# A two-layer hybrid trunk on 8 cores: load order, engine of the turned-tile copies, pool order and layer norm order changed together

**Profile.** How to read it: one execution, slowest core, us unless ns; L and a number is a source line. 1 busy time by engine, 2 the same in 40 slices (tenths; PEclk the granted TensorE clock), 3 DMA queues, 4 the chain that set the end, 5 groups by cost and what they waited for, 6 DMA issues and landing times.

```text
span 1647.8 us, 24323 instructions; the slowest of 8 cores (1626.7 to 1647.8 us)
## 1 busy us (share of the span) xinstructions
PE 1400.7 (85%) x7248; PEld 677.3 (41%) x7248; DVE 811.1 (49%) x1207; ACT 796.6 (48%) x1493; POOL 578.8 (35%) x439
## 2 busy tenths in 40 slices
PE   2799985999899999779988869989768889997797
PEld 1344433444344434345543435544323435553233
DVE  1366475422224647568875707632464417542543
ACT  3825525877333363377766731224447721234433
POOL 0164001545553600111004415532735605533626
PEclk9999999999999999899999989989979999998899
DMA  6823105221783230401227596882139796962137
GB/s 178 152 48 70 27 1 111 97 84 61 231 242 49 29 48 1 75 5 59 73 98 223 177 186 137 195 182 80 26 72 280 255 206 155 205 138 58 26 117 267
DMA packets 128990, 194.67 MB, mean 118 GB/s; under 512 B 12528, under 2 KB 92160, under 8 KB 128640
## 3 DMA queue, kind: packets, MB, share of 16 engines
q1 hardware_dynamic: 94128, 156.76, 32.0%
q0 software_dynamic: 34736, 36.35, 15.2%
HBM read 164.40 MB, written 48.23 MB: 129 GB/s over the span
## 4 chain that ended last, share of the span: by engine, by line
PE 52%; DVE 15%; DMA 10%; ACT 9%; issue 8%; SPq 3%; POOL 2%; DVEq 1%; ACTq 0%; POOLq 0%
PE psd L1013 8%; PE psf L1630 6%; PE psd L1630 5%; PE psd L1740 4%; PE psd L1194 4%; PE psf L1013 4%; DVE hT L606 4%; DMA wr<-o_w_in 4%; DVE Y L580 3%; DMA R<-out 2%; PE psd L1726 2%; PE psd L1178 2%; PE psd L1713 2%; ACT hb L1221 2%; PE psd L1676 2%
## 5 line engine op out<-in xcount | busy, mean ns | idle before, releaser
L1013 PE MATMUL psd<-hT,wr 128*128 128x512 bf16 x848 | 199.0, 380 | 4.7 <-DVE Y L505 2.5
L1630 PE MATMUL psd<-hT,wr 128*128 128x512 bf16 x512 | 124.6, 387 | 19.3 <-DMA wr<-o_w_in 18.1
L1178 PE MATMUL psd<-R,Vt 128*128 128x512 bf16 (+1 forms) x320 | 112.6, 352 | 24.1 <-ACT R L1356 20.5
L1356 ACT ACTIVATE R<-psd 128x512 bf16<-128x512 f32 (+3 forms) x214 | 111.6, 537 | 37.4 <-PE psd L1158 19.7
L1630 PE MATMUL psf<-hT,wr 128*128 128x512 bf16 x512 | 125.5, 389 | 1.7 <-DVE gbT L1858 1.7
L1013 PEld LDWEIGHTS psd<-hT,wr 128*128 128x128 bf16 x848 | 82.6, 98 | 103.7 <-issue 7.6
L964 POOL TENSOR_TENSOR gaT<-Y,gaT 128x512 bf16<-128x512 f32 x32 | 38.1, 1191 | 243.8 <-DVE Y L797 243.8
L396 POOL TENSOR_TENSOR Y<-Y 128x1024 f32<-128x1024 f32 x32 | 82.7, 2587 | 109.7 <-DVE Y L390 99.5
L376 ACT ACTIVATE qkT<-psd 128x1024 bf16<-128x1024 f32 x64 | 65.5, 1024 | 108.5 <-PE psd L1740 55.1
L1179 PE MATMUL psd<-R,onesb 128*128 128x512 bf16 (+1 forms) x320 | 112.5, 352 | 0.0
L935 POOL TENSOR_TENSOR qkT<-Y 32x512 bf16<-32x512 f32 x64 | 80.5, 1259 | 83.8 <-DVE Y L492 83.6
(11 more groups left out here) (231 smaller groups left out, 2982.1 us busy)
## 6 DMA issues: line engine op xcount, KB each, us to landing
out<-Y SPq DMA_DIRECT2D x32, 512.0 KB, 4.3
out<-qkT SPq DMA_DIRECT2D x32, 512.0 KB, 4.4
Y<-x SPq DMA_DIRECT2D x26, 512.0 KB, 7.0
wr<-e_w_in POOLq DMA_DIRECT2D x12, 1024.0 KB, 11.6
xb<-x SPq DMA_DIRECT2D x22, 512.0 KB, 3.7
wr<-o_w_in POOLq DMA_DIRECT2D x10, 1024.0 KB, 18.7
R<-cw_scratch SPq DMA_DIRECT2D x32, 320.0 KB, 6.0
Y<-blob_scratch SPq DMA_DIRECT2D x32, 320.0 KB, 4.8
```

The costliest lines, as they stand in the source:

```text
L1013: ins = e.matmul(psf[4 + n % 3][:], lhsT=w[:, k, m * 128:(m + 1) * 128], rhs=hT[:, k, c * 512:(c + 1) * 512], start=(k == 0), stop=(k == 7))
L1178: e.matmul(psf[2 + hq % 2][:, off:512], lhsT=Vt[:, kt, h * 128:(h + 1) * 128], rhs=PT[n % 3][:, off:512], start=(kt == 0), stop=last)
L1356: e.activation(out=PT[n % 3][:, off:512], in_=(psf[0], psf[1], psf[6])[n % 3][:, off:512], func=AF.Exp, scale=scale).then_inc(a_p, 1)
L1630: ins = e.matmul(bank[:], lhsT=w[:, k, m * 128:(m + 1) * 128], rhs=hT[:, k, c * 512:(c + 1) * 512], start=(k == 0), stop=(k == 7))
```

**Starting point.**

| what | us |
|---|---|
| measured, median of 3 runs (1647.9 to 1650.59) | 1649.56 |
| the profiled execution | 1649.32 |
| its span, on core 7, the slowest (cores: 1626.7 to 1647.8) | 1647.8 |
| PE busy | 1400.7 (85%) |
| DVE busy | 811.1 (49%) |
| ACT busy | 796.6 (48%) |
| POOL busy | 578.8 (35%) |
| PE's wait at line 993 (turning layer 0 tiles) for the scaled tile `hb` | 17.6 |
| PE's wait at line 1676 (convolution) for `cw_scratch` loads, 2 times | 11.5 |
| PE's wait at line 1178 (attention) for ACT, 40 times | 20.5 |
| mean granted TensorE clock of core 7 (1 is full speed) | 0.957 |

**Reference program.**

```python
# x (16, 2048, 1024) f32; D = 1024
def rms_norm(x, g): return x * rsqrt(mean(x*x, -1) + EPS) * g
# layer 0
h = rms_norm(x, pre_norm_g[0])
q, k, v, ga, pu, gb = split(h @ e_w_in, 6 x 512)        # (1024, 3072)
att  = moba_attention(rope(q), rope(k), v) * silu(ga)   # 4 heads of 128, blocks of 256, top 3 + own
pool = multiscale_pool(pu) * silu(gb)                   # 4 groups of 128 channels, windows 2, 4, 8, 16:
                                                        # (window mean - u) @ pool_w[g] * pool_scale
x = x + rms_norm(concat(att, pool) @ e_w_out, post_norm_g[0])
# layer 1
h = rms_norm(x, pre_norm_g[1])
su, gc, ca, cb, gd = split(h @ o_w_in, 5 x 512)
y = s5_ssm(su)                                          # diagonal complex scan, 32 groups of 16 x 64 states
ya, yb = split(y @ glu_w + glu_b)
ssm = ya * sigmoid(yb) * silu(gc)
g = ca * sigmoid(cb); c = depthwise_conv(g, 31 taps)
n = (c - mean(c)) * rsqrt(var(c) + EPS) * ln_g + ln_b
conv = (silu(n) @ pw) * silu(gd)
x = x + rms_norm(concat(ssm, conv) @ o_w_out, post_norm_g[1])
```

**Patch.** Nothing is computed that was not computed before. Eight things are changed:

1. The first weight matrix "v" is loaded before the input tiles from the third on: the queue of the input tiles waits for it. PE turns tile 0 before it waits for the weights.
2. VectorE instead of ScalarE copies the turned tiles of the first row to `hT`, and those of both preludes to layer 1 (in layer 0's second output, and in layer 1's first). In attention of the first row the turn and its copy lag one head group behind, and ScalarE's statistics for it move from the first to the third step of a group.
3. The pool runs by chunks of 512 rows, in each the groups 3, 2, 1, 0, in place of group by group; the 16 columns carried from chunk to chunk have buffers of their own.
4. The last pool matmul moves behind the first two score products of attention, and attention waits for the last gate only at its second head group.
5. The layer 1 matrices "cb" and "ca" are loaded in four column pieces each, alternating, and PE waits for each piece where it needs it.
6. The 16 pairs of convolution matrices have four buffers instead of three; the fourth lies in `gt`, which is loaded again after every convolution.
7. Layer norm's Ln and Exp on ScalarE move from before the first GLU sigmoid to before the fifth; the first normalise product moves from GLU step 0 to step 5.
8. The pointwise product uses three PSUM banks instead of two, and its gates begin two normalise steps earlier.

```diff
@@ -214,24 +215,38 @@
...
+order = [(0, k, b) for b in range(NB) for k in W] + [(1, k, b) for b in range(NB) for k in W1]
+def loads_to(layer, name, b):
+    j = order.index((layer, name, b))
+    return j, len([i for i in range(j % 3, j, 3) if order[i][1] not in ("cb", "ca")])
 def wtile(name, b):
-    return wr[(8 * b + W.index(name)) % 3]
+    return wr[order.index((0, name, b)) % 3]
 def w_ready(e, name, b):
-    j = 8 * b + W.index(name)
-    e.wait_ge(w_ld[j % 3], 16 * (j // 3 + 1))
+    j, n = loads_to(0, name, b)
+    e.wait_ge(w_ld[j % 3], 16 * (n + 1))
 def w1tile(name, b):
-    return wr[(16 + 9 * b + W1.index(name)) % 3]
+    return wr[order.index((1, name, b)) % 3]
 def w1_ready(e, name, b):
-    j = 16 + 9 * b + W1.index(name)
-    e.wait_ge(w_ld[j % 3], 16 * (j // 3 + 1))
+    j, n = loads_to(1, name, b)
+    e.wait_ge(w_ld[j % 3], 16 * (n + 1))
+def load_halves(e, b):
+    for m in range(4):
+        for name, col in (("cb", 3), ("ca", 2)):
+            e.dma_start(out=w1tile(name, b)[:, :, m * 128:(m + 1) * 128],
+                        in_=o_w_in[:, col * 512 + m * 128:col * 512 + (m + 1) * 128].rearrange("(k p) n -> p k n", p=128)).then_inc(h_ld[m], 16)
...
-    cols = {"su": 0, "gc": 1, "ca": 2, "cb": 3, "gd": 4}
-    j = 16 + 9 * b + W1.index(name)
+    cols = {"su": 0, "gc": 1, "gd": 4}
+    j = order.index((1, name, b))
...
@@ -289,7 +304,7 @@
...
         e.wait_ge(*((l_mm, 80) if j else (p_gtr, 8)))
-    e.activation(out=hT[:, :, tt * 128:(tt + 1) * 128], in_=psb[:, :].rearrange("p (k t) -> p k t", k=8), func=AF.Copy).then_inc(y_ht, 1)
+    e.tensor_copy(out=hT[:, :, tt * 128:(tt + 1) * 128], in_=psb[:, :].rearrange("p (k t) -> p k t", k=8)).then_inc(y_ht, 1)
...
@@ -451,6 +463,9 @@
...
+    pool_at = [(3 - q % 4, q // 4) for q in range(16)]
+    halo = Y[:, 3648:3712].rearrange("p (g t) -> p g t", g=4)
...
@@ -482,6 +497,11 @@
...
             e.scalar_tensor_tensor(out=hb[tt % 2], in0=xs[i], scalar=nst[:, 4 * tt + 2:4 * tt + 3], in1=gt[:], op0=ALU.mult, op1=ALU.mult).then_inc(n_hb, 1)
+        def turn(call, tt):
+            e.wait_ge(n_tr, 16 * call + tt + 1)
+            e.tensor_copy(out=hT[:, :, tt * 128:(tt + 1) * 128], in_=psb[:, :].rearrange("p (k t) -> p k t", k=8)).then_inc(n_ht, 1)
...
@@ -556,21 +576,26 @@
...
             def gate(q):
-                g, c = q // 4, q % 4
+                g, c = pool_at[q]
...
             e.wait_ge(a_mr, b + 1)
-            e.memset(ub[0][:, 0:16], 0.0).then_inc(i_halo, 1)
             for q in range(16):
-                g, c = q // 4, q % 4
+                g, c = pool_at[q]
...
                     gate(q - 1)
-                u, un, mi, w = ub[q % 2], ub[(q + 1) % 2], mt[q % 2], (2, 4, 8, 16)[g]
+                u, mi, w = ub[q % 2], mt[q % 2], (2, 4, 8, 16)[g]
+                if c:
+                    e.wait_ge(i_halo, 32 * b + 2 * q - 6)
+                    e.tensor_copy(out=u[:, 0:16], in_=halo[:, g, :]).then_inc(i_halo, 1)
+                else:
+                    e.memset(u[:, 0:16], 0.0).then_inc(i_halo, 1)
                 e.wait_ge(i_act, 64 * b + 32 + 2 * q + 1)
-                e.wait_ge(i_halo, 16 * b + q + 1)
+                e.wait_ge(i_halo, 32 * b + 2 * q + 1)
...
@@ -580,11 +605,7 @@
...
                     src = lev[lv % 2]
-                if q < 15:
-                    if (q + 1) % 4 == 0:
-                        e.memset(un[:, 0:16], 0.0).then_inc(i_halo, 1)
-                    else:
-                        e.tensor_copy(out=un[:, 0:16], in_=u[:, 512:528]).then_inc(i_halo, 1)
+                e.tensor_copy(out=halo[:, g, :], in_=u[:, 512:528]).then_inc(i_halo, 1)
...
@@ -795,12 +816,12 @@
...
                 e.tensor_tensor(out=ot, in0=psf[2 + hq % 2][:], in1=rinv, op=ALU.mult).then_inc(a_ot, 1)
-                if b == 0:
-                    e.wait_ge(n_tr, 16 + hq + 1)
-                    e.tensor_copy(out=hT[:, :, hq * 128:(hq + 1) * 128], in_=psb[:, :].rearrange("p (k t) -> p k t", k=8)).then_inc(n_ht, 1)
+                if b == 0 and hq:
+                    turn(1, hq - 1)
...
                     setup_dve(hq)
+            if b == 0:
+                turn(1, 15)
...
@@ -809,16 +830,25 @@
...
                 out_scale(e, b, tt)
-                if b == 1 and tt >= 1:
-                    l1_scale(e, 0, tt - 1)
+                if b == 1:
+                    if tt >= 3:
+                        l1_ht(e, 0, tt - 3)
+                    if tt >= 1:
+                        l1_scale(e, 0, tt - 1)
             if b == 1:
+                l1_ht(e, 0, 13)
                 l1_scale(e, 0, 15)
+                l1_ht(e, 0, 14)
+                l1_ht(e, 0, 15)
...
             scale_rows(0, tt)
+            if tt:
+                turn(0, tt - 1)
+        turn(0, 15)
...
@@ -841,7 +871,10 @@
...
         for tt in range(16):
-            if tt >= 6:
+            if tt == 2:
+                w_ready(e, "v", 0)
+            elif tt >= 6:
...
@@ -1062,15 +1095,16 @@
...
         def project(b):
-            w_ready(e, "v", b)
...
                 tr(0, 0)
+                w_ready(e, "v", b)
...
             else:
+                w_ready(e, "v", b)
...
@@ -1162,7 +1196,8 @@
...
             scores(1)
-            e.wait_ge(i_gb, 16 * (b + 1))
+            poolmm(b, 15)
+            e.wait_ge(i_gb, 16 * b + 15)
...
@@ -1175,10 +1210,14 @@
...
                     e.wait_ge(a_ot, 16 * b + hq - 1)
+                elif kt == 0 and hq == 1:
+                    e.wait_ge(i_gb, 16 * (b + 1))
...
                 e.matmul(psf[4 + hq % 2][:, off:512], lhsT=onesb[:], rhs=PT[n % 3][:, off:512], start=(kt == 0), stop=last).then_inc(a_pv, 1)
-                if last and b == 0:
-                    tr(1, hq)
+                if last and b == 0 and hq:
+                    tr(1, hq - 1)
+            if b == 0:
+                tr(1, 15)
...
@@ -1239,11 +1274,8 @@
...
                         stats(0, 1)
-                        turn(0, 0)
...
                         stats(0, q + 2)
-                    if q + 1 < 16:
-                        turn(0, q + 1)
...
@@ -1348,14 +1381,14 @@
...
                 off = max(0, kt * 128 - qc * 512)
-                if kt == 0 and b == 0:
-                    stats(1, hq)
...
                     hq_sum(hq - 1)
+                elif kt == 2 and b == 0:
+                    stats(1, hq)
...
@@ -1367,13 +1400,11 @@
...
                         l1_stats(e, 0, tt - 1)
-                    if tt >= 3:
-                        l1_ht(e, 0, tt - 3)
...
                 l1_stats(e, 0, 15)
-                su_evict_rest(e, 0, 13)
+                su_evict_rest(e, 0)
...
@@ -1391,7 +1422,7 @@
...
     GU = r8.bf("GU", 32, 260)
-    cw = [r8.bf("cw", 2, 640) for i in range(3)]
+    cw = [r8.bf("cw", 2, 640) for i in range(3)] + [gt[:, 0:640].bitcast(BF16).rearrange("p (c n) -> p c n", c=2)]
...
@@ -1464,11 +1495,11 @@
...
-            if p >= 3:
-                e.wait_ge(c_cv, 16 * b + p - 2)
+            if p >= 4:
+                e.wait_ge(c_cv, 16 * b + p - 3)
...
                 e.wait_ge(c_cv, 16 * b)
-            e.dma_start(out=cw[p % 3], in_=cw_d[2 * p:2 * p + 2].rearrange("c p n -> p c n")).then_inc(cw_ld[p % 3], 16)
+            e.dma_start(out=cw[p % 4], in_=cw_d[2 * p:2 * p + 2].rearrange("c p n -> p c n")).then_inc(cw_ld[p % 4], 16)
...
@@ -1518,10 +1550,10 @@
...
             all_stored(e, 1 + b)
-            if b == 0:
-                e.wait_ge(o_tm, 32)
-                e.dma_start(out=gt[:], in_=post_g[1:2, :].partition_broadcast(128)).then_inc(z_g, 16)
+            e.wait_ge(o_tm, 16 * (b + 2))
             mix(b)
+            e.wait_ge(c_cv, 16 * (b + 1))
+            e.dma_start(out=gt[:], in_=post_g[1:2, :].partition_broadcast(128)).then_inc(z_g, 16)
...
@@ -1566,8 +1598,7 @@
...
         e.wait_ge(o_mm, 32)
-        loadl1(e, "cb", 0)
-        loadl1(e, "ca", 0)
+        load_halves(e, 0)
...
@@ -1634,14 +1664,13 @@
...
                 e.wait_ge(l_su, 16 * (b + 1))
-                if j == 0:
-                    w1_ready(e, "cb", b)
-                    w1_ready(e, "ca", b)
...
             if s < 16:
+                if s % 4 == 0 and j == 0:
+                    e.wait_ge(h_ld[s // 4], 32 * (b + 1))
...
@@ -1707,10 +1736,10 @@
...
                 e.wait_ge(c_sn, 16 * b + 4 * (c + 1))
-            if n >= 2:
-                e.wait_ge(c_gd, 16 * b + n - 1)
+            if n >= 3:
+                e.wait_ge(c_gd, 16 * b + n - 2)
             for ct in range(4):
-                ins = e.matmul(psf[3 + n % 2][:], lhsT=w1tile("pw", b)[:, ct, mt * 128:(mt + 1) * 128], rhs=c16[:, ct, c * 512:(c + 1) * 512],
+                ins = e.matmul(psf[2 + n % 3][:], lhsT=w1tile("pw", b)[:, ct, mt * 128:(mt + 1) * 128], rhs=c16[:, ct, c * 512:(c + 1) * 512],
...
@@ -1820,12 +1849,14 @@
...
             means(b, 3)
-            e.wait_ge(c_dv, 8 * (b + 1))
-            e.activation(out=m2, in_=m2, func=AF.Ln, bias=EPS).then_inc(c_rs, 1)
-            e.wait_ge(c_rs, 2 * b + 1)
```

(74 more changed lines are left out.)

**Forecast.** TensorE was taken as the bound (busy 1400.7 of 1647.8 us). Terms of 10 + 14 + 14 + 10 + 3 + 8 + 10 = 69 us, less 14 us, gave 55 us: 1595 us, range 1570 to 1620.

**After the run.** Change in run time: -2.6%.

The changed kernel takes 1606.43 us (median of 4 runs, 1604.0 to 1609.71) against 1649.89 us before (median of 4 runs), a ratio of 0.974 with a 95% interval of 0.9718 to 0.9761: 43 us faster. The forecast was 1595 us, in a range of 1570 to 1620. In some executions the cores of one die had a lower granted clock and took longer; the ratios leave these out.

What follows compares the result with a forecast made beforehand.

Steps and rivals of the forecast that it cites:

- Start: Kernel start: first weights in front land at some 15 us, copies leave ScalarE; 10 us back of TensorE's 25.9 us stand.
- Copies of turned tiles on VectorE: Preludes to layer 1: VectorE's 1 us copy beside two 1.28 us scalings replaces ScalarE's; 14 us back of 24.1 us waits.
- Matrices in pieces: Layer 1 matrices "cb" and "ca": loading in pieces removes most of 18.1 us of TensorE waits, 14 us.
- The forecast's way to a slower kernel: Layer 1 loads: slow narrow pieces delay slots by 20 us a row, 30 us new waits elsewhere; about 1665 us.
- Fourth convolution buffer: Layer 1 convolution: a fourth matrix buffer takes 4 of 11.5 us of TensorE's waits.
- Pool: Layer 0 pool: new order gives little, but work before each row's last matmul hides its wait; 10 us for both rows.
- Layer norm: Layer 1 GLU: Ln, Exp and table loads stop the sigmoids four steps later, most of the wait moves; 3 us in all.
- gates and third bank: Layer 1 pointwise product: earlier gates and a third PSUM bank take half of 16.1 us of waits, 8 us.
- 14 us taken back for transfers and clock: Whole kernel: 14 us deducted from the gains for transfers that meet others and a denser TensorE's throttled clock.
- Attention: Attention of layer 0: the changed turns take 6 of 17.6 us of TensorE's waits.

**Why the prediction came out as it did.**

The main cause of the 43 us: TensorE hardly stands for transfers in layer 1 any more. With all loads of layer 1 put back (two matrices whole, three convolution buffers instead of four, the gain vector read at the head of the layer) the changed kernel took 1634.01 us and not 1606.43, a price of 25.2 us by ratios (24 us by stage lengths). With the two matrices whole and nothing else put back it was 3.8 us (6.4 by stages), so most of it, some 18 to 21 us, is the fourth buffer with the later gain vector. In the slots of row 1, at whose head no gain vector is read in either kernel, the buffer is worth 8 us.

The direction was forecast and the time lies in the range, 11 us above the 1595. The single terms were off in both directions:

- **Start, 10 us expected.** With only the order of the loads put back the kernel was 5.4 us slower (ratio; 5.2 by the stages). The weights came at 17.1 instead of 25.9 us, but the third tile was late, and the copy of the second stood behind it in VectorE's program: the V products took 56.7 us and not 49.8. The copies on VectorE, the other half of this term, gave nothing.
- **Copies of turned tiles on VectorE, 14 us expected.** This step failed. With the copies of both preludes to layer 1 back on ScalarE the kernel took 2.3 us less, within the noise. The copy itself was cheap (0.68 us, 1 us assumed); wrong was to add it to the other products of VectorE at 1.28 us each. In the prelude of row 1 the copy moved the scaling of a tile behind the start of GpSimd's residual add, and the scaling grew from 1.28 to 3.13 us; in the prelude of row 0 it had taken a median of 2.7 us in one of its groups already. And the copy stands in VectorE's program behind a product that waits for ScalarE: 20.1 of the 27.4 us that TensorE waits for copies on the slowest core are such waits, 9.0 us on the core with the fewest. The whole wait was 24.1 us before. No run kept the copies on VectorE and the scaling short, so the share of either reason is open.
- **Matrices in pieces, 14 us expected.** 3.8 us by ratio, 6.4 us by stages. The wait it was read from (18.1 us) was right, but the stand in front of row 0's slots was only 5.1 us when the matrices alone were put back, where the same row had waited 9.7 us (median of the cores) before. Something else in the change had shortened it; what, is open. The forecast's way to a slower kernel, narrow pieces that load slowly, did not occur: TensorE waits for none of them.
- **Fourth convolution buffer, 4 of 11.5 us expected.** The term was mis-sized most, to the other side: with the gain vector's place it is worth 17.5 us by stages. All but 0.7 us of the wait went on the slowest core, though 3.0 us for the scan's matrices came new. What the term had left out is the clock behind a wait: with the matrices whole in both kernels, three buffers in place of four brought 4.8 and 5.1 us of waits into the slots of the two rows, and 2.0 and 3.0 us more of TensorE's own work. From before to after, with the stand for the matrices in front gone too, TensorE's own work in the slots of row 1 fell from 158.5 to 153.3 us, with the granted clock going from 0.97 to 1.00.
- **Pool, 10 us expected.** Nothing came of it. That the order would not average the units was right, since each unit's sums start only behind the matmul of the one before. But the carried columns are now copied in front of the sums, 0.16 us and the gap to the next, which raised the four-level units' wait from 1.62 to 1.90 us and put 0.3 us on units that had none, and a row now begins with a four-level unit, for which TensorE waits 2.7 us where the first unit cost 0.3. Without the last matmul the waits for the sums of row 0 went from 9.9 to 14.0 us. The last matmul's wait fell from 5.1 to 2.1 us in row 0, and in row 1 only to 4.7. Pool and attention together are 3.7 and 3.6 us longer. No run took the pool's part back alone; this is read from the two traces.
- **Layer norm 3 us, gates and third bank 8 us expected, 11 together.** 13.7 us by ratio with all of it put back, of which the GLU is 4.7 us of stages and the pointwise product 7.0. This reading held, also that the stand moves to step 4: it is 3.4 us there, on ScalarE's two table loads of 1.28 and two passes of 1.91 us.
- **14 us taken back for transfers and clock.** The clock went the other way: the granted clock rose from 0.955 to 0.971 in the median of a die, as TensorE stood less. Transfers did meet others, at the start (the V products' 6.9 us more) and in the 3.0 us for the scan's matrices.
- **Attention, 6 us expected.** None: with statistics and turns put back the kernel took 2.1 us less, within the noise. The wait for the scaled tile (4.8 us) was traded for one for exponentials (8.9 to 19.8 us).
- **Not in the forecast.** The V products of the second row wait for one output scaling less than before. The stage is 6.3 us shorter; 3.5 us are the wait, 1.7 us the V products at the full clock, and the rest is open. It is read from the two traces, no run took it back.

Put together, 25.2 + 13.7 + 5.4 = 44.3 us come from three parts, against 43 measured. The rest is not nothing but cancels by the stages: 6.3 us won where the V products wait less, 7.3 us lost in pool and attention. That the forecast's total lies near is luck in part: the buffer's term was 13.5 us too small and the V products' wait was not in it, while the terms for copies, pool, attention and pieces were too large by more than that, and the 14 us taken off for the clock covered some of it.

**What to carry to other kernels.**

Where TensorE stands for a transfer in the middle of dense work, count more than the idle time: the matmuls behind it run at the lower clock, which here added 2 to 3 us to 5 us of waits. One more buffer in a ring whose loads are late is worth more than its waits. Before work is moved to another engine, look at what it will stand behind in that engine's program. Before it is moved to VectorE, look also at what GpSimd does at that moment: a scaling with two SBUF inputs that started 0.3 us behind a GpSimd add of 2.35 us took 3.13 us instead of 1.28, and a small operation put between two others can change which of the two comes first.

**What the runs showed of the hardware beyond what was expected.**

- VectorE and GpSimd held each other up by order of start: the same scaling took 1.28 or 3.13 us, and the same GpSimd add 3.20 or 2.35 us.
- Even a tiny copy can be caught. In the changed kernel, core 0, timeline:

```profile
688.85 1.82 POOL L991 MEMSET xb<- 128x2048 bf16 x1
688.90 3.55 DVE L608 COPY Y<-Y 128x16 f32<-128x16 f32 x1
...
689.16 3.29 DVE L612 SCALAR_TENSOR_TENSOR Y<-Y 128x512 bf16<-128x512 f32 x1
...
690.59 1.82 POOL L992 MEMSET xb<- 128x2048 bf16 x1
...
692.87 0.59 PE L1067 MATMUL psd<-Y,R 128*128 128x512 bf16 x1 [4.83 <-DVE Y L612]
```

The copy of 16 columns took 3.55 us beside two GpSimd memsets and ended with the second, at 692.45 us; 0.168 us is the median of its 32 uses. The last pool matmul of row 1 waited 4.8 us behind it, that of row 0 only 2.1. The copy saves columns for a next chunk, and here there is none: the kernel before made no such copy behind its last unit.

- Loading two matrices in eight pieces raised the packets under 512 B from 12528 to 29120 in the whole kernel; in the run that loaded them whole there were 12544. The software queue's share of DMA time is 15.2% before, 15.7% with whole matrices and 16.0% with the pieces.
